# Building Toeplitz matrices on TensorE, and a new order of setup work, in a hybrid decoder layer

## The edit

The Toeplitz matrices are made by 16 new fills, `tz`: each is the sum of eight matmuls that move a group's lags down by 16 k rows with a shifted identity as the stationary operand. `Kb` and `Tsb` have the group ahead of the column. The memset of `Tsb` and the eight transfers go. Fills of the setup are reordered; the own rows' transposes stand between the `u` fills of the first half's tokens, and the state work (`ug`, `s`, `r2`) begins two `u` fills earlier. On VectorE the products for `Rm` alternate with the row statistics, and the scale of a row comes later than its statistics, behind other work. Small loads at the start are reordered.

```diff
 fill_order():
-    o += [("mint", r, g8) for r in range(2) for g8 in range(4)]
-    o += [("ada", 2), ("ada", 3)] + [("lag", i) for i in range(16)]
-    o += [("ada", i) for i in range(4, 8)]
-    o += [("u", 0, 0, j) for j in range(8)]
-    for j in range(8):
-        o += [("u", 0, 1, j)]
-        if j in (0, 2, 4, 5):
-            o += tp(1, {0: 0, 2: 1, 4: 2, 5: 3}[j])
+    o += [("ada", 2), ("ada", 3)] + [("mint", r, g8) for r in range(2) for g8 in range(4)]
+    o += [("ada", 4), ("ada", 5)] + [("lag", i) for i in range(16)] + [("tz", i) for i in range(16)]
+    o += [("ada", 6)] + tp(1, 0) + [("ada", 7)] + tp(1, 1)
+    for n2 in range(2):
+        for j in range(8):
+            o += [("u", 0, n2, j)]
+            if n2 == 0 and 1 <= j <= 6:
+                o += tp(1, j + 1)
     for n2 in range(2):
         for j in range(8):
             o += [("u", 1, n2, j)]
-            if n < 4:
-                o += tp(1, 4 + n)
-            elif n >= 4:
-                b, r = (n - 4) // 2, (n - 4) % 2
-                if r == 0:
-                    o += [("ug", 0, b)]
-                else:
-                    o += [("s", 0, b), ("r2", 0, b)]
+            b, r = n // 2 - 1, n % 2
+            if b >= 0 and r == 0:
+                o += [("ug", 0, b)]
+            elif b >= 0:
+                o += [("s", 0, b), ("r2", 0, b)]
...
-        if k8 in (0, 2):
-            o += [("ug", 0, 6 + k8 // 2)]
+        if k8 == 0:
+            o += [("ug", 0, 7)]
...
-        Tsb = carve(88 * KB, 16 * KB, BF16).rearrange("p (n g) -> p n g", g=64)
+        Tsb = carve(88 * KB, 16 * KB, BF16).rearrange("p (g n) -> p g n", g=64)
-        Kb = carve(0, 16 * KB, BF16).rearrange("p (n g) -> p n g", g=64)
-        Kb2 = Kb.rearrange("p n (q t) -> p q t n", t=2)
+        Kb = carve(0, 16 * KB, BF16).rearrange("p (g n) -> p g n", g=64)
+        Kb2 = Kb.rearrange("p (q t) n -> p q t n", t=2)
+        shift = carve(16 * KB, 512, BF16)
...
 pe_program:
+                elif kind == "tz":
+                    i = name[1]
+                    if i == 0:
+                        e.wait_ge(shift_done, 1)
+                    if i % 2 == 0:
+                        e.wait_ge(lag_copied, i + 2)
+                        e.wait_ge(*gone(("lag", i)))
+                        e.wait_ge(*gone(("lag", i + 1)))
+                    bk = take(name).rearrange("p (g n) -> p g n", g=4)
+                    for k in range(8):
+                        ins = e.matmul(bk[:, :, 16 * k:128], lhsT=shift[0:16, 128 - 16 * k:256 - 16 * k], rhs=Kb[0:16, 4 * i:4 * i + 4, 0:128 - 16 * k], start=(k == 0), stop=(k == 7))
+                    filled_by(ins, name)
...
-                        ins = e.matmul(o, lhsT=UgT[b % 2][:, 2 * gi + g2, :], rhs=Tsb[:, :, 8 * b + 2 * gi + g2], start=False, stop=True)
+                        ins = e.matmul(o, lhsT=UgT[b % 2][:, 2 * gi + g2, :], rhs=Tsb[:, 8 * b + 2 * gi + g2, :], start=False, stop=True)
 act_program:
+                elif kind == "tz":
+                    i = name[1]
+                    e.wait_ge(*full(name))
+                    emptied_by(e.activation(out=Tsb[:, 4 * i:4 * i + 4, :].rearrange("p g n -> p (g n)"), in_=bf32(name), func=AF.Copy), name)
+                    if i == 7:
                         write_row(1, 0)
+                    elif i == 15:
                         write_row(1, 1)
 dve_program:
+            gh = [slice(0, 16), slice(16, 32)]
+            for j in range(4, 8):
+                norm_stats(0, j)
+                cprod(j - 4, Rm[0], Rm[1], bb, 9, 8, gh[0], False, rm_done)
+                norm_scale(0, j)
...
-            e.memset(Tsb, 0.0).then_inc(tz_done, 1)
+            step(e.memset(shift[0:16, :], 0.0))
+            e.tensor_copy(out=shift[0:16, 128:144], in_=identb[0:16, 0:16]).then_inc(shift_done, 1)
 sp_program:
-            for k in range(8):
-                n = 128 - 16 * k
-                dma(Tsb[16 * k:16 * k + 16, 16 * k:128, :], Kb[0:16, 0:n, :], t_in)
-            for j in range(2, 8):
-                e.wait_ge(nbf_ready, 8 + j - 1)
-                dma(xt[j % 2], xviews[1][:, j, :], x_in[j % 2])
+            for own in range(2):
+                for j in range(8):
+                    if own or j >= 2:
+                        e.wait_ge(nbf_ready, 8 * own + j - 1)
+                        dma(xt[j % 2], xviews[own][:, j, :], x_in[j % 2])
```

More of the change, by code:

```diff
@@ L73, in fill_order @@
         o += [("up", k8, 0)]
-        if k8 in (0, 2):
-            o += [("ug", 0, 6 + k8 // 2)]
+        if k8 == 0:
+            o += [("ug", 0, 7)]
         o += [("up", k8, 1), ("upt", k8)]
-        if k8 in (0, 2):
-            o += [("s", 0, 6 + k8 // 2), ("r2", 0, 6 + k8 // 2)]
+        if k8 == 0:
+            o += [("s", 0, 7), ("r2", 0, 7)]
         if k8 % 2 == 0 and k8 > 0:
@@ L415, in build @@
         lag_copied = sem("lag_copied")
-        tz_done = sem("toeplitz_zeroed")
-        t_in = sem("toeplitz_in")
+        shift_done = sem("shift_done")
         mod_done = sem("mod_done")
@@ L568, in pe_program @@
                     if (b, g2) == (0, 0):
-                        e.wait_ge(t_in, 128)
+                        for i in range(16):
+                            e.wait_ge(*gone(("tz", i)))
                     bk = take(name)
@@ L722, in act_program @@
             fun(m8, den, AF.Exp)
+            fun(LT[1], LT[1], AF.Exp)
             write_row(0, 0)
@@ L725, in act_program @@
             fun(cos1, tA, AF.Sin, scale=-SIN_SCALE, bias=HALF_PI)
[L726 to L729, removed]
+            fun(tse, fre, AF.Sin, scale=SIN_SCALE)
+            fun(tce, fim, AF.Sin, scale=-SIN_SCALE, bias=HALF_PI)
             fun(LT[2], LT[0], AF.Sin, scale=SIN_SCALE)
             fun(LT[3], LT[4], AF.Sin, scale=-SIN_SCALE, bias=HALF_PI)
+            write_row(0, 1)
             ng = 0
@@ L743, in act_program @@
                     own, j, q = name[1:]
-                    if own and j == 0 and q == 0:
-                        e.wait_ge(t_in, 128)
                     read_rows(name)
@@ L754, in act_program @@
                     e.activation(out=Kb2[0:16, 4 * (i // 2):4 * (i // 2) + 4, i % 2, 16:128], in_=ps[0:16, PLACE[name][0], :].rearrange("p (g n) -> p g n", g=4)[:, :, 16:128], func=AF.Copy).then_inc(lag_copied, 1)
-                    if i == 15:
+                elif kind == "tz":
[3 more added lines that the diff above has]
+                    if i == 7:
                         write_row(1, 0)
+                    elif i == 15:
                         write_row(1, 1)
@@ L769, in act_program @@
                         turns(0)
-                    if (own, n2, j) == (1, 0, 2):
+                    if (own, n2, j) == (1, 0, 1):
                         table(0)
@@ L896, in norm_scale, with given @@
                 ts(nmr[:, j:j + 1], mv[:, j, 0:1], rstd[:, j:j + 1], -1.0, ALU.mult, ALU.mult).then_inc(nm_ready, 1)
-            e.wait_ge(vec_in, 32)
+            def given(n):
+                e.wait_ge(fun_done, n)
+            e.wait_ge(vec_in, 16)
             ask(e.tensor_copy(out=cT, in_=cT))
             e.wait_ge(lam_in, 16)
-            answer()
-            e.tensor_copy(out=cb[:], in_=cact).then_inc(cast_done, 1)
             ask(e.tensor_copy(out=ldt, in_=ldt))
-            answer()
+            given(2)
+            ask(tt(a_t, lr, dt_t, ALU.mult))
+            ask(ts(den, a_t, 8.0))
+            kb = kv[:, 0:17].unsqueeze(1).broadcast_to([128, 32, 17])
+            b17 = lambda v: v.unsqueeze(2).broadcast_to([128, 32, 17])
+            e.wait_ge(ident_in, 32)
+            ask(tt(LT[1], b17(a_t), kb, ALU.mult))
+            step(e.tensor_copy(out=identb[:], in_=identf[:]))
+            norm_stats(0, 0)
             step(tt(th_t, li, dt_t, ALU.mult))
             step(ts(thn, th_t, 1.0 / TWO_PI))
[L908 to L913, removed]
             step(ts(tB, thn, ROUND, ROUND, ALU.add, ALU.subtract))
@@ L924, in dve_program @@
             step(ts(tB, tC, ROUND, ROUND, ALU.add, ALU.subtract))
[L925 to L938, removed]
+            ask(tt(fre, tC, tB, ALU.subtract))
+            step(ts(tB, fre, -1.0))
+            ask(tt(fim, fre, tB, ALU.max))
             step(tt(LT[0], b17(thn), kb, ALU.mult))
-            ask(tt(LT[1], b17(a_t), kb, ALU.mult))
             step(ts(LT[5], LT[0], ROUND, ROUND, ALU.add, ALU.subtract))
@@ L944, in dve_program @@
             ask(tt(LT[4], LT[0], LT[5], ALU.max))
+            norm_stats(0, 1)
+            e.tensor_copy(out=cb[:], in_=cact).then_inc(cast_done, 1)
             e.tensor_copy(out=crep[:], in_=cact.unsqueeze(2).broadcast_to([128, 16, 128])).then_inc(cast_done, 1)
-            norm_stats(0, 2)
+            given(7)
+            step(tt(abim, mag1, sin1, ALU.mult))
+            step(tt(abm1, mag1, cos1, ALU.mult))
+            step(ts(abm1, abm1, -1.0, op0=ALU.add))
             step(tt(tA, lr, lr, ALU.mult))
@@ L950, in dve_program @@
             step(e.reciprocal(out=rden, in_=den))
-            norm_scale(0, 2)
```

(77 more changed lines are left out.)

## What the kernel has to compute

```python
def _s5_branch(u, ...):                       # u = proj[..., :1024], 64 groups of 16 channels
    dt = exp(log_dt)
    ab = exp((lam_re + 1j * lam_im) * dt)     # kept as re and im; 64 states a group
    bb = (ab - 1) / lam * b
    bu = einsum('bsgh,gph->bsgp', u, bb)
    xs[t] = ab * xs[t - 1] + bu[t]            # associative scan over 2048 tokens
    y = Re(einsum('bsgp,ghp->bsgh', xs, c)) + d_skip * u
    z = gelu(y)
    return (z @ w_val) * sigmoid(z @ w_gate)

mod = silu(c) @ w_ada + b_ada                 # six vectors of 2048: sh1, sc1, g1, sh2, sc2, g2
h = layernorm(x) * (1 + sc1) + sh1
proj = h @ w_in                               # u (1024), pooled (1024), gates ga, gb (2048 each)
y_a = _s5_branch(u);  y_b = _pool_branch(proj[..., 1024:2048])
y = (sigmoid(ga) * y_a + sigmoid(gb) * y_b) @ w_out
x = layernorm(ALPHA * x + g1 * y) * ln1_g + ln1_b
h = layernorm(x) * (1 + sc2) + sh2
x = layernorm(ALPHA * x + g2 * (relu(h @ w_ff1) ** 2 @ w_ff2)) * ln2_g + ln2_b
```

## Baseline

| | before |
|---|---|
| time, median of 3 runs | 1998.93 us (1996.63 to 2002.64) |
| the profiled execution's own time | 1998.18 us |
| its span (slowest of 8 cores) | 1996.6 us (cores 1976.8 to 1996.6) |
| TensorE matmul busy | 1756.5 us (88%) |
| VectorE, ScalarE busy | 870.5 us (44%), 483.5 us (24%) |
| TensorE busy, 0 to 200 us | 7.5, 11.2, 13.0, 12.2 us of each 50 |
| TensorE busy, 200 to 500 us | 35.5, 45.0, 43.7, 38.9, 43.3, 41.1 us of each 50 |
| mean granted TensorE clock, 100 to 150 and 150 to 200 us | 0.69, 0.52 |
| bytes moved by DMA, 100 to 150 and 150 to 200 us | 147, 99 GB/s |

### Its profile

The page is one execution under the profiler, slowest core; times in us unless marked ns, Lnnn a source line. Parts: engine busy times, 40 slices in busy tenths (PEclk is TensorE's granted clock), DMA queues, the critical chain, the costliest instruction groups (busy, mean ns, idle before and its releaser), DMA issues.

```text
span 1996.6 us, 25669 instructions; the slowest of 8 cores (1976.8 to 1996.6 us)
## 1 busy us (share of the span) xinstructions
PE 1756.5 (88%) x9568; PEld 853.7 (43%) x9568; DVE 870.5 (44%) x1464; ACT 483.5 (24%) x714; POOL 95.4 (5%) x175
## 2 busy tenths in 40 slices
PE   1222798788999998999999999999999999999997
PEld 1222344444444444444445454444444444444443
DVE  5794145665544422223567653321243113321377
ACT  5326166423554311111017110011100110011011
POOL 0000000000000000000000000000000000000011
PEclk9965799999998999999999999999999999999999
DMA  6887622568654789667625687475444653274645
GB/s 167 198 148 97 138 90 43 100 114 154 129 108 109 147 192 212 137 141 154 155 57 100 114 141 137 80 137 96 85 106 66 111 98 85 43 125 69 144 75 94
DMA packets 45912, 234.35 MB, mean 117 GB/s; under 512 B 5472, under 2 KB 9952, under 8 KB 21392
## 3 DMA queue, kind: packets, MB, share of 16 engines
q0 software_dynamic: 24624, 171.45, 49.4%
q1 hardware_dynamic: 21168, 61.26, 10.6%
HBM read 378.84 MB, written 24.12 MB: 202 GB/s over the span
## 4 chain that ended last, share of the span: by engine, by line
PE 73%; DVE 12%; DMA 6%; issue 5%; ACT 4%; DVEq 0%; SPq 0%; ACTq 0%; POOLq 0%
PE bank L478 67%; DVE s_arena L875 7%; PE bank L539 3%; DMA s_arena<-spill 2%; DMA s_arena<-w_u 2%; PE bank L575 1%; DVE s_stat L888 1%; DMA spill<-s_arena 1%; DVE s_arena L1069 1%; DVE s_rstat L1145 1%; DVE s_arena L883 1%; DVE s_arena L880 1%; PE bank L573 1%; PE bank L485 1%; DMA s_arena<-w_ada 1%
## 5 line engine op out<-in xcount | busy, mean ns | idle before, releaser
L478 PE MATMUL bank<-s_arena 128*128 128x512 bf16 x6688 | 1464.2, 381 | 19.9 <-DVE s_arena L875 16.3
L478 PEld LDWEIGHTS bank<-s_arena 128*128 128x128 bf16 x6688 | 654.8, 98 | 804.7 <-issue 36.0
L875 DVE TENSOR_TENSOR s_arena<-s_arena 128x512 f32<-128x512 f32 (+11 forms) x368 | 290.5, 802 | 67.5 <-DMA s_arena<-spill 28.6
L875 DVE TENSOR_TENSOR s_arena<-bank,s_arena 128x512 f32<-128x512 f32 (+2 forms) x208 | 144.5, 712 | 247.1 <-PE bank L478 227.7
L844 ACT ACTIVATE s_modbc<-bank 128x512 bf16<-128x512 f32 x128 | 76.7, 600 | 701.5 <-PE bank L478 677.3
L875 DVE TENSOR_TENSOR s_arena<-s_modbc 128x512 bf16<-128x512 bf16 x128 | 54.4, 425 | 327.5 <-ACT s_modbc L844 324.4
L875 DVE TENSOR_TENSOR s_arena<-s_arena,bank 128x512 f32<-128x512 f32 x64 | 44.0, 687 | 243.4 <-ACT s_arena L826 136.3
L539 PE MATMUL bank<-s_arena 128*128 128x512 bf16 x512 | 120.0, 393 | 20.3 <-DMA s_arena<-w_u 14.5
L485 PE MATMUL bank<-s_identb,s_arena 128*128 128x128 bf16 x384 | 32.6, 253 | 68.3 <-ACT s_arena L670 68.3
L826 ACT ACTIVATE s_arena<-bank 128x512 f32<-128x512 f32 x64 | 38.1, 597 | 202.3 <-PE bank L478 178.8
L539 PEld LDWEIGHTS bank<-s_arena 128*128 128x128 bf16 x512 | 50.6, 101 | 81.2 <-issue 28.6
(11 more groups left out here) (112 smaller groups left out, 804.4 us busy)
## 6 DMA issues: line engine op xcount, KB each, us to landing
s_arena<-w_ff POOLq DMA_DIRECT2D x64, 1024.0 KB, 10.5
s_arena<-w_adh POOLq DMA_DIRECT2D x32, 1024.0 KB, 12.3
s_arena<-w_ada POOLq DMA_DIRECT2D x16, 1024.0 KB, 20.2
s_arena<-x_own SPq DMA_DIRECT2D x16, 1024.0 KB, 15.6
s_arena<-x_prev SPq DMA_DIRECT2D x8, 1024.0 KB, 7.7
s_arena<-w_gb POOLq DMA_DIRECT2D x8, 1024.0 KB, 10.3
spill<-s_arena SPq DMA_DIRECT2D x32, 256.0 KB, 4.8
s_arena<-w_vg POOLq DMA_DIRECT2D x8, 1024.0 KB, 9.7
```

What stands on the lines that cost most here:

```text
L478: ins = e.matmul(bk[:, 0:ncol], lhsT=lhs(kc), rhs=rhs(kc), start=(kc == 0), stop=(kc == nk - 1))
L875: return e.tensor_tensor(out=out, in0=a, in1=b, op=op)
```

## Expected

The prediction took setup waits in the first 500 us as the bound. Gains of 33 (u start), 10 (own rows), 5 (state block) and 14 (y triples) sum to 62, less 5 is 57: 1942 us, range 1918 to 1966.

## Timing with the edit

The edit saved 1.2% of the run time.

The kernel after takes 1975.46 us (median of 4 runs, 1973.02 to 1976.71) against 1998.93 us before; the ratio is 0.9879, with a 95% interval of 0.9856 to 0.9902. Runs in which the cores of one die show a lower clock are left out of every time and interval here. Forecast were 1942 us, in a range of 1918 to 1966. The profiled execution took 1976.6 us; its slowest core spans 1974.8 us, and before 1996.6 us.

What follows compares the result with a forecast made beforehand.

Steps and rivals of the forecast that it cites:

- the first u fill: Start of projection u, after setup: from 215.6 us to near 182, 33 us earlier.
- Toeplitz fills: 128 new shift matmuls in setup: 31 us at the lag matmuls' pace, 15 at twice the clock; done at 165 us.
- VectorE's tables: Setup tables on VectorE: end about 12 us earlier, at 132 us, as products fill its waits for x.
- The lag copies: ScalarE's copies of 16 lag fills in setup: near 0.6 us each instead of 2, about 10 us for all.
- The bound by volume: Transfers ahead of u: about 31 MB hardly allow u to start under 170 us.
- Own rows: Transposing own rows beside the previous half's u saves about 10 us of waits and slow clock at the second half's start.
- gave back 5 us: Deduction from the summed gain of 62 us, for own rows arriving late through shared queues.
- One state block fewer beside the pooling projection: Pooling projection: one state block fewer beside it saves about 5 us.
- The y triples: Third matmul of each y triple reads contiguous columns: about 0.22 us saved on 64 of them, 14 us.
- The way to be slower: Low-clock Toeplitz fills delay weights, own rows stall u, state chain at 9.7 us a block holds second half: about 2005 us.

Runs made afterwards that it cites:

- the five experiments: Kernel after with: scales back, 1969.6 us; one shift matmul, 1958.8; seventh ada fill before Toeplitz fills, 1978.7; own rows and state blocks back, 1982.1; first two together, 1955.8.

## Review

### Why the prediction was right in direction and too large in size

- **Main cause.** The kernel got 23.5 us faster where 57 were forecast. The forecast put the first u fill 33 us earlier, at some 182 us; on the slowest core it came 9.1 us earlier, at 206.5 us (means over the cores: 199.5 against 209.9). That is 24 of the 35 us by which the gain of the slowest core's span, 21.8 us, fell short. On that core the lags began 19 us later than forecast (151.2 against 132 us), the Toeplitz fills took 9 us longer (30.9 against 22), and the lags themselves and the wait behind the fills were each 2 us shorter. The 21.8 us consist of these 9.1 us, 5.8 in the pooling projection and 8.2 in the y stage, less 1.3 lost elsewhere. With the scales of the rows put back beside their statistics, which undoes part of the first, u came 5.2 us earlier and the time fell to 1969.6 us. With one of the eight shift matmuls, which takes 21 us off the fills, u came 10.8 us earlier and the time fell to 1958.8 us. Both together gave 185.1 us and 1955.8 us.
- **The step that failed first: VectorE's tables were to end about 12 us earlier, since products would fill its waits for rows of x, and release the lags at 132 us.** The tables ended no earlier: the last operation of the lag tables ended at 143.7 us on the mean over the cores, and at 143.2 before. The products stand behind those waits in VectorE's order and so could not fill them, and the waits grew, from 6.1 us to 12.5 us on the mean, because the rows came later. Moving the scale of a row away from its statistics made ScalarE wait 7.2 us to write row 1; the next row's load waited for that, and the queues moved nothing from 30 to 40 us. With the scales put back the tables ended at 140.0 us, still 8 us later than forecast.
- **What held the lags in the end: ada weights, a wait that the forecast left out.** The lags began at 147.1 us on the mean, 3.4 us after the tables. In every core they followed the start of the sixth ada fill by 1.8 us (149.39 and 151.17 us on the slowest), because the new order puts six ada fills ahead of them; before, four stood there and the tables came last. The sixth fill waits for weights on queues that are full, at 165 to 175 GB/s, from 110 us on, and behind the empty stretch these weights began late. With the scales put back the lags began at 141.4 us. So 5.7 of the 15 us by which the mean missed 132 are shown to come from the late scales; how the rest divides was not tried.
- **Toeplitz fills: mis-sized by 7.5 us on the mean.** The forecast named 31 us at the low clock and 15 at twice the clock, and took 22. All eight cores took 28 to 31, on the mean 29.5, at a granted clock of 0.50 to 0.56: the low clock, nearly throughout.
- **The lag copies: right.** They cost 0.44 us each in place of 2.0 us, and the memset and the transfers out of the lag table are gone.
- **The bound by volume: right in kind, too early.** "Hardly under 170 us" was the forecast's floor for u. With the fills cut, transfers ran without a gap to the first u fill, which then came at 188.7 us on the mean, and at 185.1 us with earlier rows.
- **Own rows: the saving of 10 us did not come.** It was to come from transposing the core's own rows between the u fills of the first half. The waits of 5.0 and 5.8 us in the second half turned into waits of 2.9 and 7.3 us in the first (mean over the cores of all such waits: 10.7 us before, 11.2 after), and the u fills took 146.2 us against 145.9. Transposes and state blocks put back to their places left the u fills at 145.2 us against 145.8 on the mean. The forecast gave back 5 us here; it was the whole 10.
- **One state block fewer beside the pooling projection: right.** That stage was 5.8 us shorter against a forecast of 5; with transposes and state blocks put back it was 7.7 us longer again on the mean.
- **The y triples: right mechanism, 8.2 us instead of 14.** Each y fill is made of triples of matmuls, and the third now reads contiguous columns. Its pace fell by 0.15 us, not 0.22. The two starts that the forecast itself quotes, 0.31 and 0.15 us, give 0.16, so about 10 us on 64 triples; its 14 does not follow from them. 0.15 us on 64 is 9.6 us, and new waits took some of it: TensorE's waits for VectorE ahead of a triple sum to 7.1 us after and 5.5 before, and 2.5 us of waits for ScalarE ahead of the transposes of the own u blocks (`ug`) are new. That leaves 5.5 us; the other 2.7 of the 8.2 were not traced.
- **The way to be slower.** Two of its three parts occurred: Toeplitz fills at the low clock held back the last weights, and own rows stalled the first u fills. They cut the gain and did not turn it. The third, waits of 1.6 us a block in the state chain, stands in both traces.
- **Open.** On the mean over the cores the rest, after the last transpose of z, is 4.7 us longer after (1284.9 against 1280.2), and 2.8 to 5.2 us longer than before in the five experiments. Of it 4.4 us lie before the first output projection. There TensorE waits 4.7 us for VectorE, 1.9 before, and VectorE waits 28.1 us, 23.4 before, for gate products that are loaded back; in the first 80 us of this stretch the queues are busy at a share of 0.99 in both kernels. So a gain of the earlier stages is lost in part at a wait for transfers; that was read from the traces and not tried.

### What to carry to other kernels

When setup work leaves a critical path, look at what comes to stand ahead of the next load: in a kernel whose slots are filled as fills free them, a long fill ahead of a slot's last reader delays a transfer, and starting the consumer earlier is worth nothing unless its other inputs come earlier too. Keep the operation that hands a buffer back (here a scale of one column, 0.2 us) close behind what it needs. A few microseconds of other work ahead of it can empty the queues early, and what stands behind a full queue then comes late by nearly as much: here row 1 was written 6.9 us later, and u began 5.2 us later. A wait that an in-order engine meets is only filled by work that stands ahead of it.

### What the runs showed of the hardware

- On the slowest core, 128 matmuls with 16 rows each, back to back, TensorE busy 10.00 of every 10 us for 30 us, left the granted clock at 0.50 (1.2 GHz). In the first 9.5 us of u fills with 128 rows, which followed a wait of 8.35 us, it was 0.71 on the mean, and in the 10 us after that 1.00 (2.4 GHz). Whether it is the number of rows was not tried.
- A moving operand (the one that streams through TensorE) whose 128 columns lie 64 bf16 elements apart is slower: the next matmul started 0.31 us later, and 0.16 us with contiguous columns, at full clock. The Trainium skill, page "SBUF — State Buffer", section "Door 1: The DMA port swizzle", says that consecutive accesses to one 16-byte line hit full bandwidth and that each access that crosses to a new line pays a penalty, and gives 8 bf16 elements as how far one can stride for free. The trace agrees in direction, with 0.31 against 0.16 us; the page gives no price for it.
- The same layout costs on the writing side too: ScalarE's copy of 16 by 448 elements from PSUM took 2.0 us into columns 64 elements apart and 0.44 us into contiguous ones.
